# Delta heads: every step of a head's finish two slots later in the beat

### What is the reference?

```python
def gated_delta_scan(q, k, v, g, beta):
    ...
    lower = jnp.where(strict, jnp.einsum('nbhid,nbhjd->nbhij', k_beta, kc) * decay, 0.0)
    eye = jnp.eye(cq, dtype=lower.dtype)
    t_inv = lax.linalg.triangular_solve(lower + eye, jnp.broadcast_to(eye, lower.shape), left_side=True, lower=True, unit_diagonal=True)
    u = t_inv @ v_beta
    w = t_inv @ (k_beta * jnp.exp(g_cs)[..., None])
    ...
    def step(state, inp):
        u_i, w_i, qk_i, q_i, k_i, l_i = inp
        v_new = u_i - w_i @ state
        o_i = q_i @ state + qk_i @ v_new
        state = state * l_i[..., None, None] + jnp.swapaxes(k_i, -1, -2) @ v_new
        return state, o_i
```

### Which lines change?

Each number is a slot. On TensorE and ScalarE every step of the finish gets a number two higher, with the last ScalarE step held at 24, the last slot. On VectorE the steps `u5` and `t5` do; `off_diagonal` stays at slot 2. No operation, size or wait differs.

```diff
@@ TensorE, finish @@
-                    return [(4, turned, 0), (5, turned, 1), (6, turned, 2), (8, m5t, 0), (9, m5t, 1), (10, m5t, 2),
-                            (11, u5, 0), (12, u5, 1), (13, u5, 2), (15, t5, 0), (16, t5, 1),
-                            (18, y6_, 0), (19, y6_, 1), (21, u6, 0), (22, u6, 1)]
+                    return [(6, turned, 0), (7, turned, 1), (8, turned, 2), (10, m5t, 0), (11, m5t, 1), (12, m5t, 2),
+                            (13, u5, 0), (14, u5, 1), (15, u5, 2), (17, t5, 0), (18, t5, 1),
+                            (20, y6_, 0), (21, y6_, 1), (23, u6, 0), (24, u6, 1)]
@@ ScalarE, finish @@
-                    return [(3, place, 0), (3, place, 1), (3, place, 2), (3, place, 3),
-                            (5, turned_out, 0), (6, turned_out, 1), (7, turned_out, 2),
-                            (9, y5_out, 0), (10, y5_out, 1), (11, y5_out, 2),
-                            (19, y6_out, 0), (20, y6_out, 1), (22, u6_out, 0), (23, u6_out, 1)]
+                    return [(5, place, 0), (5, place, 1), (5, place, 2), (5, place, 3),
+                            (7, turned_out, 0), (8, turned_out, 1), (9, turned_out, 2),
+                            (11, y5_out, 0), (12, y5_out, 1), (13, y5_out, 2),
+                            (21, y6_out, 0), (22, y6_out, 1), (24, u6_out, 0), (24, u6_out, 1)]
@@ VectorE, finish @@
-                    return [(2, off_diagonal), (12, u5, 0), (13, u5, 1), (14, u5, 2), (16, t5, 0), (17, t5, 1)]
+                    return [(2, off_diagonal), (14, u5, 0), (15, u5, 1), (16, u5, 2), (18, t5, 0), (19, t5, 1)]
```

### What did one profiled run look like?

How to read it: one execution, slowest core, us unless ns; L and a number is a source line. 1 busy time by engine, 2 the same in 40 slices (tenths; PEclk the granted TensorE clock), 3 DMA queues, 4 the chain that set the end, 5 groups by cost and what they waited for, 6 DMA issues and landing times. The chain is left out here.

```text
span 1625.4 us, 21047 instructions; the slowest of 8 cores (1611.4 to 1625.4 us)
## 1 busy us (share of the span) xinstructions
PE 1365.4 (84%) x7851; PEld 1183.8 (73%) x7851; DVE 784.8 (48%) x1610; ACT 636.0 (39%) x1231; POOL 595.0 (37%) x703
## 2 busy tenths in 40 slices
PE   6699798989799677587878676778999998887997
PEld 6699798989799677476777564658899897664443
DVE  3865889787878433356655343332212124241001
ACT  4544436456344555455544224232333332141100
POOL 0001426463422053867585204754555552100000
PEclk9799899999999899789989786988999999897999
DMA  7234252431412433222211106242333340682770
GB/s 221 89 99 131 69 166 74 116 113 53 127 59 67 136 110 84 59 61 54 54 36 36 23 1 196 104 143 104 130 127 125 113 153 0 218 274 104 258 258 13
DMA packets 124970, 177.11 MB, mean 109 GB/s; under 512 B 49974, under 2 KB 107990, under 8 KB 113734
## 3 DMA queue, kind: packets, MB, share of 16 engines
q1 hardware_dynamic: 78918, 153.44, 30.3%
q10 hardware_dynamic: 45952, 22.34, 4.8%
HBM read 154.35 MB, written 21.41 MB: 108 GB/s over the span
## 5 line engine op out<-in xcount | busy, mean ns | idle before, releaser
L1470 DVE SCALAR_TENSOR_TENSOR begun<-begun 128x128 f32<-128x128 f32 (+1 forms) x664 | 276.9, 485 | 11.8 <-ACT begun L1187 9.3
L111 PE MATMUL ps<-in_xh,in_wh 128*128 128x330 f32 (+3 forms) x752 | 252.6, 338 | 12.9 <-DVE in_wl L1309 11.0
L112 PE MATMUL ps<-in_xl,in_wh 128*128 128x330 f32 (+3 forms) x752 | 243.8, 326 | 0.0
L113 PE MATMUL ps<-in_xh,in_wl 128*128 128x330 f32 (+3 forms) x752 | 243.4, 326 | 0.0
L2262 POOL TENSOR_TENSOR l_wl<-l_raw,l_wh 128x2048 fp32r<-128x2048 f32 x40 | 184.8, 4623 | 156.2 <-ACT l_wh L2401 156.2
L111 PEld LDWEIGHTS ps<-in_xh,in_wh 128*128 128x128 f32 (+2 forms) x752 | 142.8, 190 | 14.2 <-DVE in_wl L1309 11.3
L112 PEld LDWEIGHTS ps<-in_xl,in_wh 128*128 128x128 f32 (+2 forms) x752 | 142.9, 190 | 0.8
L113 PEld LDWEIGHTS ps<-in_xh,in_wl 128*128 128x128 f32 (+2 forms) x752 | 142.3, 189 | 0.3
L2507 DVE TENSOR_TENSOR xown<-xown_t 128x384 f32<-128x384 f32 x32 | 46.6, 1455 | 194.8 <-ACT xown_t L2431 194.3
L2401 ACT ACTIVATE l_wh<-l_raw 128x2048 fp32r<-128x2048 f32 x40 | 76.4, 1910 | 104.9 <-PE ps L113 96.3
L1318 DVE TENSOR_TENSOR in_wl<-in_raw,in_wh 128x2048 fp32r<-128x2048 f32 (+1 forms) x26 | 61.6, 2370 | 89.3 <-ACT in_wh L1118 89.3
(11 more groups left out here) (375 smaller groups left out, 3023.3 us busy)
## 6 DMA issues: line engine op xcount, KB each, us to landing
l_raw<-arg_w SPq DMA_DIRECT2D x32, 1024.0 KB, 5.1
l_w<-arg_w SPq DMA_DIRECT2D x16, 2048.0 KB, 9.2
in_raw<-arg_w_in SPq DMA_DIRECT2D x25, 1024.0 KB, 6.5
scr<-begun ACTq DMA_DIRECT2D x52, 256.0 KB, 2.4
l_raw<-arg_w_out SPq DMA_DIRECT2D x8, 1024.0 KB, 7.4
xt<-rows SPq DMA_DIRECT2D x8, 768.0 KB, 10.2
xt<-scr SPq DMA_DIRECT2D x11, 512.0 KB, 5.7
mix<-arg_xt SPq DMA_DIRECT2D x8, 524.0 KB, 8.8
```

The costliest lines, as they stand in the source:

```text
L111: pe.matmul(out, wh, xh, start=first, stop=False)
L112: pe.matmul(out, wh, xl, start=False, stop=False)
L113: return pe.matmul(out, wl, xh, start=False, stop=last)
L1470: ins = dve.scalar_tensor_tensor(out=out, in0=src, scalar=weight(v, j), in1=out, op0=ALU.mult, op1=ALU.add)
```

### How fast was the old version?

| | |
|---|---|
| kernel, median of 2 runs | 1626.78 us (1622.71 to 1630.86) |
| the profiled execution's own time | 1627.11 us |
| its span on the slowest core (core 2) | 1625.4 us |
| spans of the 8 cores | 1611.4 to 1625.4 us |
| TensorE busy | 1365.4 us, 84% |
| VectorE busy | 784.8 us, 48% |
| ScalarE busy | 636.0 us, 39% |
| GpSimd busy | 595.0 us, 37% |

### What was predicted before the run?

The prediction took a two-beat loop through placing, GpSimd and DMA, not an engine's busy time, to set the end of most beats. A 12 us gain at best less 5 us gave about -7 us: 1620 us, range 1603 to 1637.

### Faster or slower?

Run time went down by 0.79%.

The kernel went from 1627.43 us (median of 10 runs) to 1613.87 us (median of 11): a ratio of 0.9921 with a 95% interval of 0.9901 to 0.9942, which is 12.9 us, between 9.4 and 16.1. It is faster by more than the measurement is uncertain, and by less than 2%. Two of the eleven executions after ran with the cores of one die at a lower granted clock (1706 and 1746 us); they count in that median, but in no ratio and no mean of this text.

What follows compares the result with a forecast made beforehand.

Steps and rivals of the forecast that it cites:

- a loop of two beats: Delta heads' beats: ScalarE's placing, store of blocks, GpSimd, SyncE's store and load, next placing; 78.4 us for two beats.
- The stretch from placing to the store of blocks: Part of the loop on ScalarE and TensorE, forecast to get 3 to 5 us shorter.
- The first reason: TensorE does next slots' key products and grams before asking for placed blocks; the second turn had waited 4.7 us.
- The second reason: Row transposes, for which ScalarE waits 3.8 us at 865.5, come behind fewer steps of the finish.
- The sum: Whole kernel: 12 us gain at best, 5 us taken back, net about -7 us.
- the loop's gain: Heads' beats: about 2 us gained per beat in about six beats, 12 us at best.
- The cost: Finish's last products crowd the beat's final fifth and the next beat's outside chain waits for them; 5 us taken back.
- The other side: Finish, some 27 us, starts later in beats waiting for no load; every beat ends 2 to 3 us later, about 1645 us.

### Why was the prediction right, and where its sum was off?

**What bounds the heads.** The prediction said: a loop of two beats (a beat is one stage of the pipeline of heads), from ScalarE's placing of one head's inverses over the store of the blocks of the head two later, GpSimd and two DMA trips to the placing of that head. That is the main cause of the result. Cut out of the kernel before, by letting each head place inverses that lie ready, the kernel gives back 39 us of mean span. Some 12 of them lie ahead of head 1 (heads are counted from 0), whose placing waits for GpSimd's first substitution and not for a turn of the loop: from the first placing to that of head 1 it took 40.2 us, and 28.0 with the cut. With the loop cut, the new slots cost 8.1 us of the heads' time (300.5 against 292.4 us), while with the loop in place they gain 15.4 us (316.8 against 332.2). The order of work is no better by itself. It is better for what the loop waits for. And in the middle of the heads the gain is used up: the three beats from the placing of head 2 to that of head 5 took 117.0 us before and 107.9 after, and 107.3 with the loop cut from either kernel. There the engines' programs set the beat now. ScalarE still waits for inverses ahead of heads 1, 6 and 7, 10.2, 2.8 and 4.0 us (12.5, 0.8 and 11.1 before; means of the eight cores).

**The stretch from placing to the store of blocks.** It was to lose 3 to 5 us. It lost 4.4, from 27.0 to 22.6 us. The first reason given was that TensorE does key products and grams before the placed blocks instead of behind them. It holds: moving only the placing, the transposes of the placed blocks and their copies took the stretch to 25.0 us and 8.2 us off the mean span. The second reason was half wrong: ScalarE was to wait less for the row transposes (of the blocks that it stores next), 3.8 us before, yet it waited 4.43 us at the same place after. The first group of them came early enough to be copied 13.6 us behind the placing (802.53 against 788.91), but the second stood behind products that waited for ScalarE's own copies.

**A second cause of the short stretch, not foreseen: TensorE's clock.** TensorE waited 5.45 us for the placed blocks at 842 us of the kernel before, and its first four transposes of them took 1.08 us; after the change the same four took 0.60 us. First the row of before, then that of after:

```profile
842.33 1.08 PE L1714 MATMUL ps<-ident,gd_x 128*128 128x128 f32 x4 [5.45 <-ACT gd_x L1864]
...
791.55 0.60 PE L1714 MATMUL ps<-ident,gd_x 128*128 128x128 f32 x4
```

Stretches of core 2 around that wait: busy times of TensorE's products and weight loads, VectorE, ScalarE and GpSimd, then the granted clock, DMA share and GB/s:

```profile
835.00:842.00 7.00, 1.51 (x6) 0.86 (x6) 0.58 (x2) 2.54 (x6) 5.67 (x18) 0.94 0.57 109
842.00:845.00 3.00, 2.67 (x13) 2.70 (x14) 0.62 (x2) 2.03 (x6) 2.53 (x7) 0.50 0.00 0
845.00:849.00 4.00, 4.00 (x23) 3.81 (x23) 3.50 (x16) 0.20 (x1) 3.45 (x8) 0.63 0.02 4
849.00:855.00 6.00, 6.00 (x47) 5.28 (x47) 4.29 (x16) 3.21 (x9) 5.06 (x13) 1.00 0.00 0
```

and around a placing of the kernel after:

```profile
787.00:791.00 4.00, 3.93 (x26) 3.42 (x25) 2.16 (x8) 3.93 (x11) 3.29 (x10) 0.91 0.98 280
791.00:794.00 3.00, 2.26 (x21) 2.02 (x19) 3.00 (x15) 1.63 (x7) 2.53 (x7) 1.00 0.07 19
794.00:798.00 4.00, 3.65 (x26) 3.17 (x27) 3.52 (x13) 1.87 (x4) 3.44 (x8) 1.00 0.00 0
```

After its wait TensorE came back at 0.50, the lower level of 1.2 GHz, and had 1.00 (2.4 GHz) again only in the stretch from 849 us. So part of the work that the loop waits for ran at the lower clock, behind TensorE's wait. In the kernel before, of the 32 stretches from placing to store (8 cores, four beats) the 11 at clock 1.00 lasted 25.6 to 25.9 us and the 21 at 0.50 to 0.76 lasted 26.9 to 28.5 us (clock of the 6 us that begin 2 us after the placing). After, all 32 ran at 1.00 and lasted 22.2 to 23.3 us. So of the 4.4 us some 3 are order (25.6 to 25.9 against 22.2 to 23.3 at one clock), and over 1 is clock. The two kernels with the loop cut agree: with the old slots, where no placing waited for a load, 24 stretches at 1.00 lasted 25.6 to 25.9 us and 8 at 0.72 to 0.75 lasted 27.2 to 27.6; with the new slots all 32 ran at 1.00, 22.5 to 23.4 us. With the first steps alone moved, about half of the 2 us by which the stretch was shorter is clock: 25 of 32 ran at 1.00, 24.5 to 25.5 us. The clock's part is read from the traces; no run changed the clock alone. The Trainium skill, in TensorE: Matmul & The Clock Gate, section HAM oscillation, tells of this pattern: a wait for a DMA between bursts of products lets the clock fall back, and the next burst starts slow. The trace agrees: 5.45 us of waiting, then 0.50.

**The sum.** The prediction put the loop's gain at 12 us at best; it was 17.5 us up to the last placing. This is the term that was mis-sized. From the placing of head 1 to that of head 7 the loop turns three times, and those turns lost 16.5 us (225.5 to 209.0). The stretches from placing to store lost 12.9 of them (2.9, 4.7 and 5.3), about what had been reckoned. Another 2.3 came from the step behind it, which had been left out: the load of blocks was issued 3.3 to 3.9 us behind the store before and 2.7 to 2.9 after. In all these turns it was issued as soon as the store had landed (within 0.02 us). The first copy of `y6`, which stood ahead of the load on ScalarE and now stands behind it, had ended 0.9 us or more before, so it did not hold the load; why the stores land sooner stays open. The last 1.3 us are a balance: GpSimd starts 3.1 us sooner behind the issue of the load and substitutes 0.6 us faster, and from the store of the inverses to the issue of their load it takes 2.5 us longer.

**The cost.** The prediction took back 5 us for the finish's last products, crowded into the end of the beat. With the loop in place it was 2.1 us: 1.8 from the last placing to the last copy (26.1 to 27.9), 0.3 behind it. The cost is real where nothing hides it: 8.1 us with the loop cut, 3.4 of them in the last finish; and the later steps of the finish moved alone gave back most of what their shorter stretch had gained: 7.1 us less up to the last placing, 4.0 more in the last finish and 1.1 behind it, and a mean span of 1619.4 us against 1618.7. So 17.5 less 2.1 makes 15.4 us in the heads, and the kernel shows 12.9 (9.4 to 16.1), where the prediction had 12 less 5, 7 us.

**The other side.** A finish that starts later and stretches every beat by 2 to 3 us was named as the way to a slower kernel. With the loop cut it appears, 8.1 us over eight heads, less than half of what was named, and not in every beat: the four beats with a preparation and a window scan take 1.5 us less together, the other three 6.2 more and the last finish 3.4. In the kernel itself the placing had been waiting in many beats anyway, so the later slot was mostly free.

**How it reads from a profile.** TensorE is the busiest engine, 84% of the span, and its work did not change. The Trainium skill, in Perfetto Trace Analysis, section Optimization Strategy, advises finding the gaps, the semaphore that ends them and what feeds it, and making that start sooner. The trace agrees here: the gap was TensorE's wait for placed blocks, 39.8 us on one core, and what started sooner was a DMA issue two beats earlier, the store of the blocks.

### What carries over to other kernels?

When a wait ends with data that came round over other engines, follow it back until it returns to the waiting engine, and count how many beats it spans: a microsecond taken off the part of the loop that an engine's program order sets is worth one per turn, and a turn here was two beats. That holds until the programs themselves set the beat, as they do after this change in the middle of the heads. Put work that does not need the late data ahead of the wait, and the work that feeds the next turn ahead of what merely uses this one; then look at the end of the beat, where the displaced steps pile up. To learn whether an order is good in itself or good for the loop, feed the waiting step with data that lie ready, in both versions, and compare the beats with those of the whole kernel: that shows too how much the loop still has to give.

### What did the runs show of the hardware?

The waits of TensorE had a price behind them that its idle time does not show. After a wait of 5.45 us the granted clock was 0.50, and the stretch that followed, 28 us of work of several engines, came out 1.0 to 2.9 us longer than the same stretch at 1.00 in the same kernel (26.9 to 28.5 against 25.6 to 25.9 us). With the old slots and the loop cut the same two levels of length appear: 25.6 to 25.9 us at 1.00, 27.2 to 27.6 at 0.72 to 0.75. With only the placing and the transposes behind it put later, TensorE still waited 21.8 us for placed blocks on core 2, in seven pieces as before (39.8 us before), and the clock behind the placings of heads 2 to 5 was 1.00 in 25 of 32 stretches on the eight cores (11 of 32 in the kernel before).
